# One core, two-layer streaming encoder step: in attention TensorE transposes the tile two steps back before it issues the scores of the new tile

## Chip, cores and metric
One core of a Trainium2 chip. The metric is the time of one execution in device microseconds, the median of several runs. Engine names are those of the profile: PE is TensorE, DVE VectorE, ACT ScalarE, POOL GpSimd, SP SyncE.

## What is computed
One inference step of a two-layer encoder for 1024 prompt frames and 32 sample frames with D = 1024: an mLSTM layer with its MLP, then differential attention over shared keys and values with its MLP. The change touches the attention core alone. It has 8 heads, and each head has two maps:

```python
s = jnp.einsum('bqhcd,bkhcd->bchqk', q, k) * (HD_B ** -0.5)      # c = 2 maps, 64 rows each
allowed = (kpos[None, :] // CHUNK) <= (qpos[:, None] // CHUNK)
p = jax.nn.softmax(jnp.where(allowed, s, NEG_INF), axis=-1)
w = p[:, 0] - lam * p[:, 1]
return jnp.einsum('bhqk,bkhe->bqhe', w, v)
```

Around it stand the dense products: query projection ahead of it, output projection behind it, and the two MLPs, all in three float32r products per block.

## The kernel before
Each engine runs its own hand-written queue, and semaphores join them. A loop over pairs of heads (`att_turn_of_loop`, one on TensorE, one on ScalarE, one on VectorE) goes through 18 tiles per turn: `Tile(q, m)` with `i = m % 9`. Tile i = 0 to 7 has 128 queries and (i + 1) * 128 keys, tile 8 the 32 sample queries and 544 keys. The first head pair (`first`), the two in the middle and the last (`last`) share the code.

A tile goes through these steps; each line number is one of the profile:
- `att_scores` (L757 to L781, TensorE): scores of both maps into PSUM, chunk by chunk and in each chunk map 0, then map 1 (L771), and for tiles 0 to 7 a small matmul with a mask for each map (L780). It waits for `a_exp`: in tiles 0 and 4 to 8 for both exponentials of the tile before, in tiles 1 to 3 for those of the tile before that one, since short tiles use alternating banks.
- `att_max` (L1927, VectorE): the negative maximum of each map (L1929).
- `att_exp` (L1324, ScalarE): exponentials of each map, with sums (L1330; a second record reads the sum).
- `att_share` and `att_combine` (L1899, L1907, VectorE): the factor, and first map + factor * second map (L1909), counted by `a_comb`. VectorE does these for tile m - 1 between and behind the two maxima of tile m.
- `att_turn` (L783 to L792, TensorE): transposes the combined map in blocks of 128 keys (L790) into PSUM banks 4 and 5. It waits for the eviction of the turn before (`a_t`) and for its own combine (`a_comb`).
- `att_turned` (L1339, ScalarE): evicts that to TT (L1344). It is ScalarE's first step of tile m + 2, ahead of the exponentials of that tile.
- `att_values` (L794, TensorE): the product with the values (L804), one tile later, into bank 6.
- `att_take` (L1895, VectorE): copies the output (L1897, OC); VectorE's first step, four tiles later.

In the same queues stand other steps: `att_cache` (L839, TensorE, tile 0: transposes the cached keys), `att_fill` (L821, tiles 2 to 7: twelve matmuls each of the next head's query projection, not in the last head), `att_out` (L808, tiles 6 to 8: transposes the finished output of the head before; ScalarE evicts it at L1337, and the values wait for that since they write the same bank). In tile 0 ScalarE copies the cached keys (L1295) and splits a weight block (L916), and VectorE follows with its part (L1405) ahead of its next copy at L1897. In the last head VectorE and ScalarE also split the input of the output projection (L1507, L1310).

On TensorE tile m is: scores of m, turn of m - 2, output transposes, cache, fill, values of m - 3.

Of the kernel before, what the change touches and what calls it, by code (L numbers as in the profile page):

```python
# [61 lines left out]
def stream_step(nc, x_prompt, x_sample, cache_k, cache_v, state_c, state_n, state_m, w_in, b_i, b_f, g_h, w_out,  # L62
# [3 lines left out]
    with ExitStack() as ctx:  # L66
# [5 lines left out]
        def sem(name):  # L72
            if name not in sems:
                sems[name] = ctx.enter_context(nc.semaphore(name))
            return sems[name]
# [142 lines left out]
        TPT = 2 * (NT + 1)  # L218
# [173 lines left out]
        def _(pe):  # L392
# [364 lines left out]
            def att_scores(t, first):  # L757
                back = 1 if t.i in (0, 4, 5, 6, 7, 8) else 2
                if not (first and t.i < back and t.hp == 0):
                    pe.wait_ge(sem("a_exp"), 2 * t.n + (2 - 2 * back))  # L760
                if t.i == 0:
                    pe.wait_ge(bank_free, 3 * t.h + (RING + G_Q + 3))
                    pe.wait_ge(sem(f"k_in{t.hp}"), 16 * t.h + (32 - 16 * t.hp))
                if t.sample:
                    pe.wait_ge(sem("kc_in"), t.h + 1)
                    pe.sem_inc(sem("sample_step"), 1)
                for c in range(0, t.keys, 512):
                    w = min(512, t.keys - c)
                    for m in range(2):
                        r = slice(64 * m, 64 * m + 64)  # L770
                        mm = pe.matmul(PS[t.f, t.bank(m, c), 0:w], QQ[r, t.hp, t.q0:t.q0 + t.L],  # L771
                                       KK[r, t.hp, t.k0 + c:t.k0 + c + w], start=True,
                                       stop=t.sample or c + w < t.keys, skip_group_check=True)
                        if t.sample and c + w == t.keys:
                            mm.then_inc(sem("a_scores"), 1)
                if not t.sample:
                    w = t.keys - (t.keys - 1) // 512 * 512
                    for m in range(2):
                        r = slice(64 * m, 64 * m + 64)
                        pe.matmul(PS[t.f, t.bank(m, t.keys - 1), w - P:w], MA[r, :], MB[r, :], start=False, stop=True,  # L780
                                  skip_group_check=True).then_inc(sem("a_scores"), 1)  # L781

            def att_turn(t):  # L783

                pe.wait_ge(sem("a_t"), t.n)
                pe.wait_ge(sem("a_comb"), t.n + 1)
                if t.sample:
                    pe.sem_inc(sem("sample_step"), 1)
                for b, K in t.blocks:
                    mm = pe.transpose(PS[0:K, 4 + b // 4, (b % 4) * t.L:(b % 4 + 1) * t.L],  # L790
                                      P0[t.f, t.third, b * P:b * P + K], ident[t.f, t.f])
                mm.then_inc(sem("a_turned"), 1)  # L792

            def att_values(t, first):  # L794

                pe.wait_ge(sem("a_t"), t.n + 1)
                if not (first and t.n < 1):
                    pe.wait_ge(sem("a_oc"), t.n)
                if t.i == 0:
                    pe.wait_ge(sem(f"v_in{t.hp}"), 24 * t.h + (48 - 24 * t.hp))  # L800
                if t.sample:
                    pe.sem_inc(sem("sample_step"), 1)
                for b, K in t.blocks:
                    mm = pe.matmul(PS[t.f, 6, 0:P], TT[0:K, t.par, b, t.f], VV[0:K, t.hp, t.v0 + b, :],  # L804
                                   start=b == 0, stop=b == len(t.blocks) - 1)
                mm.then_inc(sem("a_out"), 1)

            def att_out(h, hp, r, taken):  # L808

                pe.wait_ge(sem("a_oc"), taken)  # L810
                pe.wait_ge(sem("a_on"), h + 1)
                pe.wait_ge(sem("a_otc"), 3 * h + r)
                if r == 2:
                    pe.sem_inc(sem("sample_step"), 1)
                for j in range(4 * r, min(4 * r + 4, NCH)):
                    L = P if j < NT else DEC
                    c = (j % 4) * P
                    mm = pe.transpose(PS[:, 6, c:c + L], OC[0:L, hp, j, :], ident[0:L, 0:L])
                mm.then_inc(sem("a_oT"), 1)

            def att_fill(q, t):  # L821

                s = (t.hp + 1) % 2
                i0 = 12 * FILL.index(t.i)
                g = i0 // 24
                unit0 = G_Q + 3 * (t.hp + 1)
                if i0 == 0:
                    pe.wait_ge(sem("kc_in"), t.h + 1)
                    pe.wait_ge(w_lo, 2 * q + (U_Q + t.hp + 2))
                if i0 % 24 == 0:  # L830
                    pe.wait_ge(bank_free, 6 * q + (RING + unit0 + g))
                for k in range((i0 % 24) // 3, (i0 % 24) // 3 + 4):
                    ws = slice(k * P, k * P + P)
                    mm = three(PS[:, 7, 0:G], WH[:, s, ws], WL[:, s, ws], XH[:, k, grp(g)], XL[:, k, grp(g)],
                               k == 0, k == KB - 1)
                if i0 % 24 == 12:
                    mm.then_inc(mm_done, 1)

            def att_cache(q, t):  # L839

                pe.wait_ge(sem("ck_in"), 32 * q + (16 * t.hp + 16))
                pe.wait_ge(bank_free, 6 * q + (RING + G_Q + 3 * (t.hp + 1)))
                for b in range(4):
                    mm = pe.transpose(PS[:, 7, b * P:b * P + P], CK[:, b, :], ident[:, :])
                mm.then_inc(sem("a_ckT"), 1)

            def att_turn_of_loop(q, first=False, last=False):
                for m in range(TPT + (3 if last else 0)):
                    t = Tile(q, m)
                    if m < TPT:  # L850
                        att_scores(t, first)
                    if m - 2 < TPT and not (first and m < 2):
                        att_turn(Tile(q, m - 2))
                    if m < TPT and t.i in OUT_ROUND and not (first and t.hp == 0):
                        att_out(t.h - 1, 1 - t.hp, OUT_ROUND.index(t.i), t.n - 3)
                    if m < TPT and t.i == 0:
                        att_cache(q, t)
                    if m < TPT and t.i in FILL and not (last and t.hp == 1):
                        att_fill(q, t)
                    if not (first and m < 3):  # L860
                        o = Tile(q, m - 3)
                        if m < TPT and t.i in OUT_ROUND and not (first and t.hp == 0):
                            pe.wait_ge(sem("a_otc"), 3 * t.h + (OUT_ROUND.index(t.i) - 2))
                        att_values(o, first)

            pe.wait_ge(sem("att_set"), ATT_SET)
            att_turn_of_loop(0, first=True)
            with pe.Fori(1, NPAIR - 1) as q:
                att_turn_of_loop(q)
            att_turn_of_loop(NPAIR - 1, last=True)  # L870

            def out_behind(k):
# [1208 lines left out]
```

## Time and profile before
| | us |
|---|---|
| median of 3 runs | 2846.2 |
| lowest, highest run | 2845.55, 2850.4 |
| profiled execution | 2850.09 |
| its span | 2847.6 |
| TensorE busy (share of the span) | 2680.3 (94%) |
| VectorE, ScalarE busy | 1302.6 (46%), 759.7 (27%) |
| mean granted TensorE clock | 0.972 |

A row of the timeline reads: start in us, duration in us, engine, line, operation, tiles written and read, shapes, count; in square brackets the engine's idle time before it and what ended that. Records of one line that follow each other are merged into one row. Each float32 matmul shows as two records.

### The profile page before, as it was taken

How to read it: one execution, taken by the hardware profiler on the slowest of the kernel's cores; microseconds unless marked ns; L12 is line 12 of the kernel's file. 1: busy time of each engine (PE TensorE's matmuls, PEld its weight loads, DVE VectorE, ACT ScalarE, POOL GpSimd, SP SyncE). 2: the span in 40 equal slices, each digit the busy share in tenths (PEclk: the TensorE clock that was granted, in tenths of full speed). 3: DMA queues.
4: the chain of work that ended last, by engine and by line, in shares of the span. 5: the costliest groups of instructions: out<-in, count | busy, mean ns of one | idle time of the engine just before them, and what ended most of it. 6: DMA issues, size and time to landing. Idle time of an engine off the chain costs nothing.

```text
span 2847.6 us, 43534 instructions
## 1 busy us (share of the span) xinstructions
PE 2680.3 (94%) x17021; PEld 2578.9 (91%) x17021; DVE 1302.6 (46%) x2371; ACT 759.7 (27%) x1418; POOL 241.5 (8%) x251
## 2 busy tenths in 40 slices
PE   7998887989999999999899899988999999999998
PEld 6998886989999999998899777767989999999997
DVE  5323555573333333337422566665573333333336
ACT  4102443341111111114211445554331111111113
POOL 0000000010011001110000000000011011100110
PEclk8999987999999999999999999999999999999999
DMA  3224542111111111111232221121111111111111
GB/s 109 96 96 122 121 112 87 45 38 45 45 45 48 47 44 44 44 45 45 81 108 83 83 68 53 60 84 31 30 45 45 45 45 51 44 44 44 44 45 69
DMA packets 253168, 176.58 MB, mean 62 GB/s; under 512 B 14408, under 2 KB 242208, under 8 KB 253072
## 3 DMA queue, kind: packets, MB, share of 16 engines
q1 hardware_dynamic: 172352, 109.57, 12.9%
q10 hardware_dynamic: 80720, 65.69, 7.8%
q8 instruction: 65, 1.06, 0.2%
q14 instruction: 31, 0.25, 0.0%
HBM read 141.05 MB, written 34.12 MB: 62 GB/s over the span
## 4 chain that ended last, share of the span: by engine, by line
PE 72%; issue 16%; DVE 7%; ACT 4%; POOL 1%; DMA 0%; ACTq 0%; SPq 0%; POOLq 0%; DVEq 0%
PE PS L397 22%; PE PS L398 21%; PE PS L399 21%; PE PS L771 3%; ACT P L1330 2%; PE PS L804 2%; PE PS L790 1%; DVE Y L1436 1%; DVE XL L1428 1%; DVE AS L1929 1%; DVE SQ L1458 1%; DVE X L1438 1%; DVE SQ L1449 1%; PE PS L449 0%; DVE WL L1405 0%
## 5 line engine op out<-in xcount | busy, mean ns | idle before, releaser
L397 PE MATMUL PS<-XH,WH 128*128 128x352 f32 x2976 | 983.7, 331 | 28.5 <-DVE STG L1721 16.2
L399 PE MATMUL PS<-XH,WL 128*128 128x352 f32 x2976 | 967.3, 325 | 0.0
L398 PE MATMUL PS<-XL,WH 128*128 128x352 f32 x2976 | 967.2, 325 | 0.0
L397 PEld LDWEIGHTS PS<-XH,WH 128*128 128x128 f32 x2976 | 569.5, 191 | 33.9 <-DVE STG L1721 14.0
L398 PEld LDWEIGHTS PS<-XL,WH 128*128 128x128 f32 x2976 | 570.6, 192 | 0.0
L399 PEld LDWEIGHTS PS<-XH,WL 128*128 128x128 f32 x2976 | 568.9, 191 | 0.0
L397 PE MATMUL PS<-HH,WH 128*128 128x352 f32 x1440 | 468.1, 325 | 0.0
L399 PE MATMUL PS<-HH,WL 128*128 128x352 f32 x1440 | 466.7, 324 | 0.0
L398 PE MATMUL PS<-HL,WH 128*128 128x352 f32 x1440 | 464.6, 323 | 0.0
L916 ACT ACTIVATE WH<-WR 128x1024 fp32r<-128x1024 f32 x184 | 193.9, 1054 | 772.3 <-PE PS L399 592.0
L1405 DVE TENSOR_TENSOR WL<-WR,WH 128x1024 fp32r<-128x1024 f32 x184 | 226.3, 1231 | 235.5 <-ACT WH L916 235.5
L1829 DVE TENSOR_TENSOR Y<-Y,PS 128x352 f32<-128x352 f32 x288 | 149.9, 520 | 313.8 <-PE PS L399 312.9
L2015 POOL TENSOR_TENSOR M<-MT 128x352 f32<-128x352 f32 x192 | 184.1, 960 | 1179.4 <-DVE MT L1809 1179.4
L1809 DVE SCALAR_TENSOR_TENSOR MT<-PS,RB 128x352 f32<-128x352 f32 x192 | 100.6, 524 | 389.4 <-PE PS L399 379.7
L397 PEld LDWEIGHTS PS<-HH,WH 128*128 128x128 f32 x1440 | 271.7, 189 | 0.0
L398 PEld LDWEIGHTS PS<-HL,WH 128*128 128x128 f32 x1440 | 270.9, 188 | 0.0
L399 PEld LDWEIGHTS PS<-HH,WL 128*128 128x128 f32 x1440 | 269.8, 187 | 0.0
L1193 ACT ACTIVATE HH<-MT 128x352 fp32r<-128x352 f32 x192 | 95.6, 498 | 542.6 <-DVE MT L1809 542.4
L1582 DVE TENSOR_TENSOR STG<-PS,RB 128x352 f32<-128x352 f32 x93 | 48.2, 523 | 191.7 <-PE PS L399 191.6
L1929 DVE TENSOR_REDUCE AS<-PS 128x1 f32<-128x128 f32 (+5 forms) x144 | 107.6, 748 | 52.9 <-PE PS L780 47.2
L804 PE MATMUL PS<-VV,TT 128*128 128x128 f32 (+2 forms) x656 | 91.7, 287 | 24.7 <-DVE OC L1897 13.2
L1330 ACT ACTIVATE P<-PS,AS 128x128 f32<-128x128 f32 (+5 forms) x144 | 105.5, 738 | 28.2 <-DVE AS L1929 24.3
(231 smaller groups left out, 2278.9 us busy)
## 6 DMA issues: line engine op xcount, KB each, us to landing
WR<-in_w_up SPq DMA_DIRECT2D x64, 512.0 KB, 4.0
WR<-in_w_down SPq DMA_DIRECT2D x64, 512.0 KB, 3.4
proj_s<-STG ACTq DMA_DIRECT2D x24, 528.0 KB, 2.7
WR<-in_w_in_a SPq DMA_DIRECT2D x24, 512.0 KB, 3.8
CH<-proj_s ACTq DMA_DIRECT2D x8, 1024.0 KB, 11.7
WR<-in_w_kv SPq DMA_DIRECT2D x16, 512.0 KB, 3.8
out<-OT ACTq DMA_DIRECT2D x16, 512.0 KB, 3.3
OG<-proj_s ACTq DMA_DIRECT2D x8, 528.0 KB, 4.6
```

The costliest lines, as they stand in the source:

```text
L397: pe.matmul(out, lh, rh, start=start, stop=False)
L398: pe.matmul(out, lh, rl, start=False, stop=False)
L399: return pe.matmul(out, ll, rh, start=False, stop=stop)
L804: mm = pe.matmul(PS[t.f, 6, 0:P], TT[0:K, t.par, b, t.f], VV[0:K, t.hp, t.v0 + b, :], start=b == 0, stop=b == len(t.blocks) - 1)
L916: act.activation(WH[:, s, :], WR[:, s, :], ACT.Copy).then_inc(w_hi, 1)
L1193: act.activation(HH[:, m, grp(g)], MT[:, n % 2, :], ACT.Square).then_inc(sem("h_hi"), 1)
L1330: act.activation(t.first_map() if m == 0 else t.second_map(), t.score(m), ACT.Exp, bias=t.number(m), accum_out=t.total(m)).then_inc(sem("a ...
L1405: dve.tensor_tensor(WL[:, s, :], WR[:, s, :], WH[:, s, :].bitcast(F32), ALU.subtract).then_inc(w_lo, 1)
L1809: dve.scalar_tensor_tensor(MT[:, n % 2, :], PS[:, bank, 0:G], 0.0, RB[:, grp(g)], ALU.max, ALU.mult)\
L1829: dve.tensor_tensor(y, y, PS[:, 3 * b + g, 0:G], ALU.add).then_inc(bank_free, 1)
L1929: dve.tensor_reduce(t.number(m), t.score(m), AX, ALU.max, negate=True).then_inc(sem("a_max"), 1)
L2015: pool.tensor_tensor(M2[:, n % 2, :], MT[:, n % 2, :], MT[:, n % 2, :], ALU.mult)\
```

## The change
In TensorE's loop the statement that issues the turn of tile m - 2 moves ahead of the statement that issues the scores of tile m. Nothing else changes.

```diff
             def att_turn_of_loop(q, first=False, last=False):
                 for m in range(TPT + (3 if last else 0)):
                     t = Tile(q, m)
+                    if m - 2 < TPT and not (first and m < 2):
+                        att_turn(Tile(q, m - 2))
                     if m < TPT:
                         att_scores(t, first)
-                    if m - 2 < TPT and not (first and m < 2):
-                        att_turn(Tile(q, m - 2))
                     if m < TPT and t.i in OUT_ROUND and not (first and t.hp == 0):
                         att_out(t.h - 1, 1 - t.hp, OUT_ROUND.index(t.i), t.n - 3)
```

## Rows read from the trace of the kernel before
**Rows 1.** The page's first part: busy us, share of the span and instructions by engine.
```profile
PE 2680.3 (94%) x17021; PEld 2578.9 (91%) x17021; DVE 1302.6 (46%) x2371; ACT 759.7 (27%) x1418; POOL 241.5 (8%) x251
```
**Rows 2.** By stretch, heads 5 and 6: length, busy us (instructions) by engine, granted clock, DMA.
```profile
1812.60:1856.60 44.00, 40.94 (x299) 33.63 (x298) 29.36 (x62) 23.07 (x56) 1.79 (x1) 1.00 0.20 61
1856.60:1902.00 45.40, 42.35 (x297) 35.13 (x296) 29.35 (x62) 23.07 (x56) 1.79 (x1) 0.96 0.19 60
```
**Rows 3.** Waits of TensorE in head 4: waiting line, releaser, us in total, times, longest.
```profile
PE PS L804 <- ACT SQ L1337: 1.0, 1, 1.0
...
PEld PS L771 <- ACT P L1330: 1.0, 4, 0.3
```
**Rows 4.** Timeline of head 4: combines in tiles 4 to 8, scores one tile later.
```profile
1789.05 0.74 DVE L1909 SCALAR_TENSOR_TENSOR P<-P,AS 128x512 f32<-128x512 f32 x1
1790.11 1.56 PE L771 MATMUL PS<-KK,QQ 64*128 64x512 f32 x8
1793.99 0.88 DVE L1909 SCALAR_TENSOR_TENSOR P<-P,AS 128x640 f32<-128x640 f32 x1
1795.15 1.77 PE L771 MATMUL PS<-KK,QQ 64*128 64x512 f32 x8
1799.51 1.01 DVE L1909 SCALAR_TENSOR_TENSOR P<-P,AS 128x768 f32<-128x768 f32 x1
1801.16 1.99 PE L771 MATMUL PS<-KK,QQ 64*128 64x512 f32 x8
1805.99 1.14 DVE L1909 SCALAR_TENSOR_TENSOR P<-P,AS 128x896 f32<-128x896 f32 x1
1807.90 1.11 PE L771 MATMUL PS<-KK,QQ 64*32 64x512 f32 x8 [0.25 <-ACT P L1330]
1810.60 1.26 DVE L1909 SCALAR_TENSOR_TENSOR P<-P,AS 128x1024 f32<-128x1024 f32 x1
1812.62 0.49 PE L771 MATMUL PS<-KK,QQ 64*128 64x128 f32 x4
```
**Rows 5.** Timeline, tile 0 of head 5: the turn behind its scores, and the next step.
```profile
1813.26 1.09 PE L790 MATMUL PS<-ident,P 128*128 128x128 f32 x8
1814.19 0.60 PE L844 MATMUL PS<-ident,CK 128*128 128x128 f32 x4
```
**Rows 6.** Timeline of head 5: from the eviction in tile 0 to the values in tile 1.
```profile
1813.88 0.27 DVE L1929 TENSOR_REDUCE AS<-PS 128x1 f32<-128x128 f32 x1
...
1814.39 1.08 ACT L1344 ACTIVATE TT<-PS 128x512 f32<-128x512 f32 x2 [2.02 <-PE PS L790]
...
1815.70 0.38 ACT L1330 ACTIVATE P<-PS,AS 128x128 f32<-128x128 f32 x1
...
1818.78 0.28 DVE L1897 COPY OC<-PS 128x128 f32<-128x128 f32 x1
...
1819.21 1.02 PE L804 MATMUL PS<-VV,TT 128*128 128x128 f32 x7 [1.61 <-DVE OC L1897]
```
**Rows 7.** Timeline of TensorE in head 0, tile 2: scores, and the first turn.
```profile
1596.00 0.89 PE L771 MATMUL PS<-KK,QQ 64*128 64x384 f32 x4
...
1600.01 0.30 PE L790 MATMUL PS<-ident,P 128*128 128x128 f32 x1 [2.90 <-DVE P L1909]
```
**Rows 8.** TensorE by stretch: length, busy us (instructions), granted clock, DMA.
```profile
1602.00:1605.00 3.00, 3.00 (x15) 0.73 0.91 256
...
1863.00:1866.00 3.00, 2.85 (x13) 0.50 0.56 162
```
**Rows 9.** Timeline of the last head: end of the chain of combines, scores and turns.
```profile
1944.04 1.15 DVE L1909 SCALAR_TENSOR_TENSOR P<-P,AS 128x896 f32<-128x896 f32 x1
...
1945.71 1.11 PE L771 MATMUL PS<-KK,QQ 64*32 64x512 f32 x8 [0.90 <-ACT P L1330]
...
1948.41 1.26 DVE L1909 SCALAR_TENSOR_TENSOR P<-P,AS 128x1024 f32<-128x1024 f32 x1
...
1950.34 1.04 PE L790 MATMUL PS<-ident,P 128*128 128x128 f32 x8
```

## The prediction
> **What bounds the kernel now.** I read the page first: TensorE is busy for 94% of the span, so the question is what its idle time near the change is worth [rows 1]. Then the table by stretch, cut at the scores of each tile 0: a head of attention is nine tiles and lasts 44.0 us, of which TensorE is busy 40.9, VectorE 29.4 and ScalarE 23.1; some heads last 45.4 us at a lower granted clock [rows 2]. The change acts in eight such heads and nowhere else.
>
> Third, the waits of TensorE in one middle head. Its idle time of about 3 us is in three places: 1.0 us over four tiles for the exponentials, ahead of the scores of tiles 4 to 7, with another 0.25 at tile 8; 1.0 us at tile 8 for ScalarE's eviction of the previous head's output; and 1.6 us at tile 1, ahead of the values, for a VectorE copy [rows 3, 4, 6]. Heads 1 to 6 show the same. The first two look like idle time that a turn could fill.
>
> Fourth, the timeline of that head: when does the combine end, without which a turn cannot start? In tile 7 it starts at 1805.99 and lasts 1.14 us, so it ends at 1807.13, 0.8 us before the scores of tile 8 start (1807.90) [rows 4]. Today's turn follows those scores and never feels it. Today's limit is the exponentials; the combine is close behind.
>
> **The change part by part.** Two statements change places. Nothing is added or removed: the same transposes, score and mask matmuls, waits and DMAs, and the two score maps were already issued alternately, which costs nothing and brings nothing. No DMA and no statement of SP, ScalarE, VectorE or GpSimd moves. What moves is the wait of the turn for the combine (and for the eviction of the turn before it): it now stands ahead of the scores on TensorE's queue. Behind it are queued the scores, the output transposes, the fill of the next query projection and the values; VectorE's maximum of the new tile waits for the scores.
>
> *New wait, tiles 4 to 8 and the next tile 0.* In tile m the scores end later by the length of one turn, because it now precedes them. Maximum, share, maximum and combine hang on the scores, so the combine also ends that much later. Eight transposes take 1814.19 - 1813.26 = 0.93 us, 0.116 us per block of 128 keys [rows 5]; the turn inside tile m has m - 1 blocks. From the end of a VectorE result to TensorE's start I take 0.15 us, from the copy that ends at 1818.78 + 0.28 = 1819.06 and the values at 1819.21 [rows 6]. So the next turn starts at (end of combine) + (turn) + 0.15, and I compare it with the time at which the scores start there today [rows 4]:
> tile 5: 1789.79 + 0.35 + 0.15 = 1790.29 against 1790.11, +0.18;
> tile 6: 1794.87 + 0.46 + 0.15 = 1795.48 against 1795.15, +0.33;
> tile 7: 1800.52 + 0.58 + 0.15 = 1801.25 against 1801.16, +0.09;
> tile 8: 1807.13 + 0.70 + 0.15 = 1807.98 against 1807.90, +0.08;
> tile 0: 1811.86 + 0.81 + 0.15 = 1812.82 against 1812.62, +0.20.
> Together +0.9 us per head. The wait for exponentials goes, and a wait for the combine that is slightly longer takes its place. The shorter wait at tile 8 (the turn's eviction now runs beside the scores) saves nothing: the turn of tile 0 waits for the combine anyway. Bounds: if all hand-overs took 0.05 us, +0.4; if each took 0.25, +1.4. Tiles 1 to 3 have cover: long values and fills precede their turns, and combines of short maps; I take 0 for them.
>
> *Old wait, tile 1.* The values wait there for a chain that begins at tile 0: eviction of the eight-block turn (ScalarE, from 1814.39, 1.08 us), two exponentials, cache copy, weight split on ScalarE and VectorE, copy, values at 1819.21 [rows 6]. Counted from 1814.19, where scores and turn are both done [rows 5], the second exponential starts at 1815.70, 1.51 us on. In the new order the eviction starts when the turn ends and runs beside the scores; then the second maximum is last: it ends at 1813.88 + 0.27 = 1814.15, which is 0.89 after the scores' end at 1813.26, so the exponential could start 0.92 us after both are done. The chain is 0.59 us earlier and the 1.6 us wait becomes 1.0. Bounds: 0 (a link that I don't see) to 0.65 (if the second maximum came a little sooner, too).
>
> *Sum.* Heads 1 to 6: 0.9 - 0.6 = +0.3 each, +1.8. Head 0 has no old wait of tile 1 to shorten: +0.9. Besides, its tile 2 issues scores at 1596.00 and then waits 2.90 us for the first combine, until 1600.01 [rows 7]; the new order puts these scores (with their masks 1600.01 - 2.90 - 1596.00 = 1.1 us) behind that wait, so they lose their cover: +1.1 at the full clock, up to 2.1 because the stretch behind the wait runs partly at 1.2 GHz (granted clock 0.73 in 1602 to 1605) [rows 8]. I take 1.1, as the slow stretch should end at the same time. Head 7 has no fill, and from tile 1 to 6 VectorE has a split of the next phase's input in each tile ahead of its maximum, so delayed scores mostly hide. It gains the 0.6 at tile 1; at its end the scores of tile 8 go from 1945.71 to 1944.04 + 1.15 + 0.15 + 0.81 = 1946.15, the last long combine from 1949.67 to 1950.11, and its turn could start at 1950.26 where it starts at 1950.34 today [rows 9]: no loss by itself, some 0.3 with what tile 7 carries in. I take -0.3 (bounds -0.6 and +0.6). Total: 1.8 + 0.9 + 1.1 - 0.3 = +3.5 us.
>
> A rule of the Trainium skill speaks on the hand-over (Advanced Engine Details and Errata, Network/Comms): a sequencer reads a semaphore's value in 50 to 100 ns. The row has 0.15 us behind a VectorE result. By the page's figure the five waits of a head would together be some 0.4 us shorter and, as an estimate, the sum about +0.7 us; I go by the row.
>
> **Against which time.** The profiled execution took 2850.1 us with a span of 2847.6; the median of the runs is 2846.2 and one of them took 2850.4. I read that spread as the clock: in heads 1, 2 and 6 it falls behind the 1.6 us wait of tile 1 (granted 0.50 in 1863 to 1866 [rows 8]) and the head takes 45.4 - 44.0 = 1.4 us more [rows 2]; three such falls make 4.2. The profiled execution would come to 2853.6 with the same falls, the median to 2846.2 + 3.5 = 2849.7.
>
> **The rivals.**
> *Cover holds (faster).* If the combine, against my sum, came before TensorE is free, then the waits for exponentials (1.3 us), half of that at tile 8 (0.5) and 0.6 at tile 1 would all go: 2.4 us in seven heads, -17, so 2829. For it: today every combine ends 0.3 to 0.8 us ahead of the next scores [rows 4]. Against it: turn and hand-over take 0.50 to 0.96 us, which is more than that in each of the five tiles. It decides where turn plus hand-over is shorter than that lead.
> *Clock (slower).* The new order puts two waits into the 3 us between the scores of tile 8 and the turn of tile 0: about 0.5 for the output eviction (half of today's 1.0, the other half being the turn's own eviction) and 0.7 for the combine (that half and the 0.2 of the sum). If together they act like the 1.6 us wait of tile 1, the clock falls in each of seven heads: 7 x 1.4 = 9.8, so 2859.5. For it: the fall behind a 1.6 us wait in three of seven heads. Against: there are values between the two, and the 1.0 us wait of tile 8 today brings no fall. It decides when the clock falls in four heads or more. The opposite is as near: the wait of tile 1 shrinks to 1.0, and the three falls may go; since the median hardly holds them, that gives 2846 to 2850, inside "same".
> *Longer waits (slower).* All upper bounds: hand-overs of 0.25 (+0.5 in seven heads, 3.5), tile 1 without gain (+0.6 in seven heads, 4.1), head 0 at half clock (+1.0): up to 2858.
> *Short hand-over.* 0.05 us at each wait: 0.5 us less in seven heads, 2846.2. The page's figure above is in favour, the rows are against.
> *Nothing at all.* That the swap has no effect can't be: the turn's wait does change its place. Effects that cancel are the forecast.
>
> **How the numbers follow.** Forecast 2849.7 (+0.1%), chance 0.45, own range 2846.5 to 2851.9; short hand-over or fewer falls of the clock 0.12; cover holds 0.11; clock 0.12; longer waits 0.20. A measurement of this kernel tells about 0.2% from no change, 5.7 us: faster is under 2840.5, slower over 2851.9. Faster 0.11, same 0.57, slower 0.32. The range takes in the short hand-over and all of the longer waits, and leaves out the cover case and the worst of the clock: 2843 to 2858.
>
> **What would show it.** TensorE's waits for the exponentials at the scores are gone, and waits of turns for the combine (VectorE L1909) stand in their place, about 0.2 to 0.5 us each in tiles 5 to 8 and 0.7 at tile 0; the wait of the values for the copy falls from 1.6 to 1.0; ScalarE's wait for the turn is shorter; head 0's wait at its first turn grows to 4 us. A head without a fall of the clock lasts 44.3 us. I am wrong if a middle head is under 43.5 (the combine is not late) or over 45 with the clock at its upper level (a link that I don't see), or if falls of the clock outweigh both.

## The result: slower by 0.31%, and the profile after

| | before | after |
|---|---|---|
| median of 8 runs, us | 2847.9 | 2856.8 |
| lowest to highest, us | 2844.8 to 2854.6 | 2851.9 to 2862.3 |
| ratio after / before, 95% interval | | 1.0031 (1.0019 to 1.0043) |
| profiled execution, span, us | 2850.1, 2847.6 | 2853.8, 2852.0 |
| head 0, us | 40.4 | 44.2 |
| heads 1 to 6, us each (no fall of the clock) | 44.0 | 44.9 to 45.0 |
| last head, us | 53.5 | 54.6 |

A head is counted from its cache transposes (L844) to those of the next, the last one to the first matmul of the output projection (L397). These lengths repeat to about 0.1 us from head to head, while attention as a whole begins at 1585 to 1597 us in the profiles shown here although nothing ahead of it differs; so the heads tell more than the total of one execution.

Three heads of the kernel before (1, 2 and 6) hold a fall of the clock [rows 2, 8]; heads 1 to 6 of the changed kernel hold none, in the one execution of each that was profiled. Counted by heads without a fall, the eight heads cost 3.7 + 6 * 0.98 + 1.0 = 10.6 us more (the 1.0 of the last head includes a lower granted clock, 0.91 against 0.94). The three falls take 4.7 us off that difference, so attention as a whole is 5.9 us longer in these two profiles. The spans differ by 4.4 us, because attention starts 3.8 us earlier in the changed kernel's profile and what follows it takes 2.3 us longer, neither of which the change touches. The medians differ by 8.9.

The table by stretch of the changed kernel, head 4 (columns as in [rows 2]):

```profile
1769.80:1814.80 45.00, 41.90 (x298) 33.59 (x296) 29.17 (x62) 24.19 (x58) 1.79 (x1) 1.00 0.19 59
```

Its waits of TensorE, to be held against [rows 3]:

```profile
PE PS L790 <- DVE P L1909: 1.7, 4, 1.0
PE PS L804 <- DVE OC L1897: 1.0, 1, 1.0
PE PS L804 <- ACT SQ L1337: 0.3, 1, 0.3
```

No scores wait for exponentials any more. Turns (L790) wait for the combine (L1909) instead; the wait for the copy went from 1.6 to 1.0 us and that for the output eviction from 1.0 to 0.3. The timeline of the changed kernel, head 4, shows where; it answers to [rows 4] and [rows 6]:

```profile
1794.06 0.87 DVE L1909 SCALAR_TENSOR_TENSOR P<-P,AS 128x640 f32<-128x640 f32 x1
1795.08 0.74 PE L790 MATMUL PS<-ident,P 128*128 128x128 f32 x5 [0.34 <-DVE P L1909]
...
1811.78 1.26 DVE L1909 SCALAR_TENSOR_TENSOR P<-P,AS 128x1024 f32<-128x1024 f32 x1
1813.19 1.06 PE L790 MATMUL PS<-ident,P 128*128 128x128 f32 x8 [0.96 <-DVE P L1909]
1814.18 0.49 PE L771 MATMUL PS<-KK,QQ 64*128 64x128 f32 x4
...
1819.25 2.02 PE L804 MATMUL PS<-VV,TT 128*128 128x128 f32 x16 [0.96 <-DVE OC L1897]
```

The combine ends at 1794.06 + 0.87 = 1794.93 and the turn starts 0.15 us later; at tile 0 it is 1813.04 and again 0.15 us. TensorE had been idle for 0.34 and 0.96 us by then.

Net of the old waits that they replace, the new waits make the stretches from the values to the next tile 0.76 us longer per head; against that stand 0.73 us saved at tile 1, so together they account for nearly nothing. The 0.97 us of head 4 must come from somewhere else, and it does, from a place where nothing waits. Tile 3 of the changed kernel, with the weight loads (PEld) of TensorE:

```profile
1780.84 0.44 PE L790 MATMUL PS<-ident,P 128*128 128x128 f32 x2
1781.21 0.30 PEld L771 LDWEIGHTS PS<-KK,QQ 64*128 64x128 f32 x4 [0.17 <-issue]
1781.21 1.13 PE L771 MATMUL PS<-KK,QQ 64*128 64x512 f32 x4
```

and of the kernel before, where the fill follows the same turn:

```profile
1783.06 0.44 PE L790 MATMUL PS<-ident,P 128*128 128x128 f32 x2
1783.23 0.19 PEld L397 LDWEIGHTS PS<-XH,WH 128*128 128x128 f32 x1
1783.26 0.41 PE L397 MATMUL PS<-XH,WH 128*128 128x352 f32 x1
```

The same two transposes are followed by the next matmul after 0.20 us in the old order and after 0.37 us in the new one. In the new order the weight load of the scores starts 0.17 us after the last load has ended, and no engine is named as its releaser; in the old order the fill's load starts while the transposes run. Segment by segment (turn, scores, masks, what follows, fill) the new order takes +0.16, +0.22, +0.17, +0.17, +0.14, +0.13 us in tiles 2 to 7, -0.03 in tile 8 and +0.12 in tile 0: 1.08 us per head. I call this the order cost. With the 0.76 and -0.73 above and -0.14 from shorter values in tiles 1 and 3 it makes the 0.97.

The order cost has an opposite on the other side of the turn. Where values give way to scores, as in tile 3 of the kernel before, the load of the scores isn't started early either, although nothing waits:

```profile
1781.78 0.30 PEld L771 LDWEIGHTS PS<-KK,QQ 64*128 64x128 f32 x4 [0.20 <-issue]
```

Values that give way to a turn, as in tile 2 of the changed kernel, let its load start 0.11 us ahead of its matmul:

```profile
1776.01 0.14 PEld L790 LDWEIGHTS PS<-ident,P 128*128 128x128 f32 x1
1776.12 0.27 PE L790 MATMUL PS<-ident,P 128*128 128x128 f32 x1
```

So the 1.08 is gross. From the start of one group's last matmul to the start of the next group's first, values to scores take 0.20 us and values to turn 0.11. In tile 2 the values before it are 0.09 us shorter for that, and the net cost is 0.07; in tile 3, which has the values of the sample tile before it, nothing comes back and it is the full 0.22. In tiles 5 to 8 the new waits hide this gain.

### The profile page after: what moved, and what is told of

Read it like the earlier page. It is cut to its first block, busy times and chain, and to the rows that moved or that the text cites. A ratio compares the mean times of both kernels' runs of the same rounds, so it can differ in the third digit from the quotient of the medians.

```text
span 2852.0 us, 43534 instructions
## 1 busy us (share of the span) xinstructions
PE 2682.6 (94%) x17021; PEld 2572.5 (90%) x17021; DVE 1300.9 (46%) x2371; ACT 767.2 (27%) x1418; POOL 241.5 (8%) x251
## 3 DMA queue, kind: packets, MB, share of 16 engines
q8 instruction: 66, 1.08, 0.2%
## 4 chain that ended last, share of the span: by engine, by line
PE 71%; issue 16%; DVE 10%; ACT 2%; DMA 1%; POOL 1%; SPq 0%; ACTq 0%; DVEq 0%; POOLq 0%
PE PS L397 21%; PE PS L398 21%; PE PS L399 21%; PE PS L771 3%; DVE AS L1929 2%; PE PS L790 1%; DVE P L1909 1%; DVE Y L1436 1%; PE PS L804 1%; DVE XL L1428 1%; DVE SQ L1458 1%; DVE X L1438 1%; DVE SQ L1449 1%; PE PS L449 0%; PE PS L780 0%
## 5 line engine op out<-in xcount | busy, mean ns | idle before, releaser
L397 PE MATMUL PS<-XH,WH 128*128 128x352 f32 x2976 | 982.7, 330 | 29.5 <-DVE STG L1721 16.7
L397 PEld LDWEIGHTS PS<-XH,WH 128*128 128x128 f32 x2976 | 568.0, 191 | 38.7 <-DVE STG L1721 14.8
L397 PE MATMUL PS<-HH,WH 128*128 128x352 f32 x1440 | 468.2, 325 | 0.0
L397 PEld LDWEIGHTS PS<-HH,WH 128*128 128x128 f32 x1440 | 271.7, 189 | 0.0
L1794 DVE TENSOR_TENSOR HL<-M,HH 128x352 fp32r<-128x352 f32 x192 | 101.9, 531 | 13.6 <-POOL M L2015 13.6
```

The source lines that it names most:

```text
L397: pe.matmul(out, lh, rh, start=start, stop=False)
L1794: dve.tensor_tensor(HL[:, m, grp(g)], M2[:, n % 2, :], HH[:, m, grp(g)].bitcast(F32), ALU.subtract)\
```

## The experiments

Two theories of the loss were set against each other: W, the turn's wait for the combine, which is late because VectorE does it behind both maxima; and O, the order cost just shown. The clock is a third.

**1. The combine earlier, in the changed kernel** (`after_early`). VectorE's share and combine of tile m - 1 move ahead of the maxima of tile m, into the time in which VectorE waits for the scores.

```diff
 def att_turn_of_loop(q, first=False, last=False):     # VectorE
+    if m - 1 < TPT and not (first and m < 1):
+        att_share(Tile(q, m - 1))
+        att_combine(Tile(q, m - 1))
     if m < TPT:
         ...
         att_max(t, 0)
-    if m - 1 < TPT and not (first and m < 1):
-        att_share(Tile(q, m - 1))
-    if m < TPT:
         att_max(t, 1)
-    if m - 1 < TPT and not (first and m < 1):
-        att_combine(Tile(q, m - 1))
```

> The changed kernel, but VectorE does share and combine of tile m-1 ahead of both maxima of tile m instead of between and behind them, in the time in which it waits for the scores. Theory W (the loss is the turn's wait for the combine, which VectorE's order makes late): the waits of turns for the combine, 1.7 us in a middle head of the changed kernel, go to under 0.2 us, and a head falls from 44.9 to about 43.2 us; over eight heads the time falls below the kernel before by 4 to 6 us. Theory O (transposes ahead of scores cost TensorE time where nothing waits): the segment from the fill of tile 2 to the fill of tile 3, where TensorE has no wait, stays at 5.10 us against 4.89 before. A third possibility, that another wait is right behind the combine: the head stays above 44.5 us.

Measured: 2837.4 us, ratio to the kernel before 0.9957 (0.9941 to 0.9974), and by the medians 0.7% faster than the change alone. Head 4 by stretch, and its waits:

```profile
1757.80:1800.10 42.30, 40.84 (x300) 33.39 (x296) 30.02 (x63) 23.37 (x58) 1.79 (x1) 1.00 0.20 63
```
```profile
PE PS L804 <- DVE OC L1897: 1.0, 1, 1.0
PE PS L804 <- ACT SQ L1337: 0.3, 1, 0.3
```

No turn waits for a combine any more, and the head falls from 45.0 to 42.3 us, 0.9 further than the waits alone. In tiles 5 to 8 the stretch from the values to the next turn shrinks by 0.33, 0.49, 0.27 and 0.45 us where the profile had shown 0.16, 0.34, 0.11 and 0.29 us of idle time: a wait cost some 0.16 us more than the idle time shown. The time is 10.4 us below the kernel before, where 4 to 6 were expected; in the profiles 4.7 of the difference are the three falls of the clock, of which heads 1 to 6 hold none here. W holds for what waits. The order cost stays: from the fill of tile 2 to the fill of tile 3 it is 5.08 us here, 5.10 in the changed kernel and 4.89 before.

**2. The same edit in the kernel before** (`before_early`).

> The kernel before, with VectorE's share and combine ahead of both maxima. In the old order of TensorE no turn waits for a combine, so theory W gives only what the second exponential gains by an earlier second maximum: the waits for the exponentials fall from 1.3 to some 0.8 us, a head goes from 44.0 to 43.4 to 43.9 us. If it falls as far as the changed kernel with the same edit (43.2), the place of the turn brings nothing by itself.

Measured: 2854.8 us, ratio 1.0027 (1.0011 to 1.0042): slower, which I had not expected. A head without a fall of the clock did get shorter, but by 0.1 to 0.2 us only; the loss is in the last head, 62.3 us against 53.5. Head 5 and the last head by stretch (for the last head busy time of TensorE alone, then granted clock):

```profile
1805.10:1848.90 43.80, 40.86 (x299) 33.59 (x297) 29.78 (x63) 22.64 (x56) 1.79 (x1) 1.00 0.20 61
```
```profile
1892.80:1955.10 62.30, 45.67 (x264) 0.78 0.19 61
```

VectorE in that last head, tile 5 to 6:

```profile
1918.94 1.32 DVE L1507 SCALAR_TENSOR_TENSOR XL<-STG,GN,XH 128x1056 fp32r<-128x1056 f32 x1 [0.52 <-ACT XH L1310]
1920.18 0.28 DVE L1897 COPY OC<-PS 128x128 f32<-128x128 f32 x1
1920.38 0.15 DVE L1902 RECIPROCAL AS<-SM 128x1 f32<-128x1 f32 x1
1920.57 0.22 DVE L1904 SCALAR_TENSOR_TENSOR AS<-SM,AS,lam 128x1 f32<-128x1 f32 x1
1920.82 0.89 DVE L1909 SCALAR_TENSOR_TENSOR P<-P,AS 128x640 f32<-128x640 f32 x1
1921.62 1.82 DVE L1929 TENSOR_REDUCE AS<-PS 128x1 f32<-128x768 f32 x2
```

Here VectorE has no spare time ahead of the maxima: share and combine (1920.38 to 1921.62, 1.24 us) stand between the split (L1507) and the maxima, which feed the exponentials; behind these ScalarE does its part of the next split (L1310), for which VectorE's split waits. The lower clock explains little of the 8.8 us: in experiment 6 the last head has 0.84 and takes 54.4. So an edit that is free in seven heads is paid in the eighth. And the early combine without the moved turn brings almost nothing in a head: each needs the other.

**3. The change in tile 0 alone** (`only0`; lines from L850 on are numbered 3 higher).

```diff
+    ahead = m < TPT and t.i in (0,) and not (first and m < 3)
+    if ahead:
+        att_turn(Tile(q, m - 2))
     if m < TPT:
         att_scores(t, first)
-    if m - 2 < TPT and not (first and m < 2):
+    if not ahead and m - 2 < TPT and not (first and m < 2):
         att_turn(Tile(q, m - 2))
```

> The turn ahead of the scores in tile 0 of each head alone; in tiles 1 to 8 as before. Theory W: the scores of tile 8 aren't delayed, so the combine for this turn ends at its old time, 0.8 us before the old start of the scores, and the turn does not wait; the chain to the values of tile 1 is 0.6 us earlier. Head 44.0 to 43.4 us, time 3 to 4 us below the kernel before. Theory O: 0.1 us less gain. If the turn waits as in the changed kernel (0.96 us), the head is 44.0 or more.

Measured: 2836.5 us, ratio 0.9963 (0.995 to 0.9976). Head 4 by stretch, and the combine, the turn of tile 0 and the values of tile 1 in its timeline:

```profile
1763.50:1806.80 43.30, 40.88 (x298) 33.56 (x296) 29.37 (x62) 23.23 (x58) 1.80 (x1) 1.00 0.20 62
```
```profile
1803.31 1.26 DVE L1912 SCALAR_TENSOR_TENSOR P<-P,AS 128x1024 f32<-128x1024 f32 x1
...
1805.23 1.04 PE L790 MATMUL PS<-ident,P 128*128 128x128 f32 x8
...
1811.27 2.02 PE L804 MATMUL PS<-VV,TT 128*128 128x128 f32 x16 [0.96 <-DVE OC L1900]
```

The combine ends at 1804.57, the turn starts at 1805.23 without a wait, and the wait at tile 1 is 1.0 us instead of 1.6. A part of the change, at one tile in nine, is worth 0.7 us a head. The time fell by 11.2 us where 3 to 4 were expected: the heads at equal clock give 4.9 (0.4 and 0.6 of it in head 0 and the last), and in the profile another 4.7 are the falls of the clock, which heads 1 to 6 don't hold here. The same turn costs a wait of 0.96 us when the scores of tile 8 have been put off as well.

**4. The change in tiles 1, 2 and 3 alone** (`only123`; the diff of 3 with `t.i in (1, 2, 3)`).

> The turn ahead of the scores in tiles 1, 2 and 3 alone, where the combine is long done. Theory W: no new wait, a head stays at 44.0 us within 0.1. Theory O: the segment from the fill of tile 2 to the fill of tile 3 grows from 4.89 to 5.10 us as in the changed kernel and that of tile 4 with it, a head takes 44.2 to 44.4 us.

Measured: heads of 44.4 us where the clock holds. There is one run, of 2842.3 us, which lies inside the spread of the kernel before (2838.7 to 2855.3) and tells nothing by itself. Head 3 by stretch (its bounds are rounded to 0.1 us), to be held against [rows 2]:

```profile
1717.90:1762.20 44.30, 41.06 (x298) 33.55 (x297) 29.30 (x63) 22.98 (x56) 1.79 (x1) 1.00 0.19 61
```

No turn waits in these heads, and they take 0.4 us more: O holds beside W. The segments of tiles 2 and 3 take +0.14 and +0.20 us (0.37 us from turn to scores in tile 3, as in the changed kernel), the values before tile 2 are 0.09 shorter, and the other 0.17 is a new wait of the scores of tile 4 for the exponentials of tile 3, which are later behind later scores.

**5. The change in tiles 4 to 8 alone** (`only4to8`).

> The turn ahead of the scores in tiles 4 to 8 alone. Theory W and O: the waits for the combine in tiles 5 to 8 and the order cost in tiles 4 to 7 as in the changed kernel, +1.0 us; the output wait at tile 8 0.6 us shorter; no wait of a turn at tile 0, since the scores stand ahead of it: a head of 44.3 to 44.6 us. If tiles 4 to 8 alone bring the whole loss, 44.9 us.

Measured: heads of 44.7 to 44.9 us where the clock holds; there is one run, of 2859.8 us. The waits of TensorE in head 3 (L1912 is the combine, L1900 the copy, L1333 the exponentials):

```profile
PE PS L804 <- DVE OC L1900: 1.6, 1, 1.6
PE PS L790 <- DVE P L1912: 0.8, 3, 0.3
PE PS L771 <- ACT P L1333: 0.7, 1, 0.7
PE PS L804 <- ACT SQ L1340: 0.3, 1, 0.3
```

It is 0.3 above my middle: at tile 0 no turn waits, as expected, but the scores do, 0.7 us for the exponentials of tile 8. So the chain through tile 8 is late through its exponentials, too, if less than through its combine (0.96 us in the changed kernel), and it costs whichever of the two stands first on TensorE. The range was missed; heads 1 to 3, with 44.8 to 44.9, lie at the alternative.

**6. The change in tile 8 alone** (`only8`).

> The kernel before, with the turn ahead of the scores in tile 8 alone. The wait of the values for the output eviction falls from 1.0 to some 0.4 us, and the turn of tile 0 stays behind its scores, which cover the later combine: a head of 43.3 to 43.5 us against 44.0. If the delay of the combine costs at tile 0 what it does in the changed kernel, 43.9 us or more.

Measured: heads of 43.4 to 43.5 us where the clock holds, as expected, but 44.9 to 45.2 us in four of the heads 1 to 6; there is one run, of 2848.3 us. Heads 4 and 5 by stretch (busy time of TensorE alone, then granted clock):

```profile
1767.10:1812.30 45.20, 42.31 (x298) 0.96 0.19 59
1812.30:1855.70 43.40, 40.77 (x298) 1.00 0.20 62
```

A gain of 0.5 us per head at one place, and falls of the clock of 1.7 us in most heads: they are worth more than the edit, but they come in the kernels that keep the 1.6 us wait of tile 1 (this one, the kernel before, the experiments 2, 4 and 5: 11 of their 30 heads 1 to 6), and none came in the 36 such heads of the changed kernel and of the experiments 1, 3, 7 and 8, where that wait is 1.0 to 1.2 us. That is one profiled execution of each kernel; why some heads with the longer wait hold a fall and others don't stays open.

**7. Both edits, and tiles 1 to 3 in the old order** (`mix_early`), **and tiles 8 and 0 alone with the early combine** (`e08_early`).

> VectorE's share and combine ahead of both maxima, and the turn ahead of the scores in tiles 0 and 4 to 8 alone; in tiles 1 to 3 the old order. If the order cost (some 0.4 us per head in tiles 1 to 3, seen where no wait stands) and the waits for the combine are two separate terms, a head goes from 42.3 us (both edits in all tiles) to 41.9 us and the time some 3 us below that kernel. If the two are one effect, the head stays at 42.3 us.

> VectorE's share and combine ahead of both maxima, and the turn ahead of the scores in tiles 8 and 0 alone, where it shortens the waits of the values (for the output eviction at tile 8, for the copy at tile 1). From 43.8 us a head with the old order of TensorE: 0.6 us less at each of the two places, 42.6 us. If the gain lies in tiles 4 to 7 (waits for the exponentials), the head stays above 43 us.

Measured: `mix_early` 2831.1 us, ratio 0.9947 (0.9929 to 0.9964), head 42.1; `e08_early` 2834.7 us, ratio 0.9957 (0.9941 to 0.9974), heads 1 to 6 42.0 to 42.3. Head 4 of the first:

```profile
1749.20:1791.30 42.10, 40.64 (x300) 33.37 (x296) 29.99 (x63) 23.50 (x58) 1.79 (x1) 1.00 0.20 64
```

Of the 0.4 us expected from tiles 1 to 3, 0.2 came, which fits the 0.25 that remains there when the wait of tile 4 in experiment 4 is left out. And moving the turn in tiles 4 to 7 is worth nothing once the combine is early (42.1 in both); the two places that pay are tiles 8 and 0. My figure of 42.6 for `e08_early` was too high. Against head 5 of experiment 2, tile 1 gives the 0.6 expected, but tile 8 gives 1.2 in place of 0.6: 0.76 from its first matmul to the values, and 0.42 in the values ahead of it, since the turn there, unlike the scores (0.27 us of idle time), does not wait for the exponentials.

**8. The last head in VectorE's old order** (`best`: `mix_early` in heads 0 to 6; in the last head the old VectorE order and the turn ahead in tile 0 alone).

> Heads 0 to 6 as in the kernel with the turn ahead of the scores in tiles 0 and 4 to 8 and VectorE's combine ahead of the maxima; in the last head, which has no fill, the old order on VectorE and the turn ahead of the scores in tile 0 alone. In the last head VectorE's own chain (split of the next phase's input, copy, maxima) sets the pace, and share and combine ahead of the maxima lengthen it: that head took 57.5 us with the early combine, 53.0 with the old VectorE order and the turn ahead in tile 0. If that is the cause, it goes back to 53.0 us and the time falls by 4 to 5 us, to some 2827. If the lower clock of the last head is the cause by itself, it stays above 56 us.

Measured: the last head is 53.1 us against 57.4 in `mix_early`, as expected:

```profile
1884.80:1937.90 53.10, 38.80 (x265) 0.90 0.24 77
```

The time is 2831.5 us, ratio 0.9935 (0.9919 to 0.995). The 4.3 us of the last head don't show in the median, which is that of `mix_early`; the two intervals overlap, and their runs spread over 6 and 10 us, so the comparison can't tell. Both are faster than the kernel before by more than 0.35%.

## Why the prediction was right in direction and short in size

- *Limit now, and where the change acts.* Right: of the three waits named one went (exponentials) and two shrank (output eviction, copy), and the combine took the place of the exponentials. One size was misread. The 1.0 us over four tiles is the standstill of the weight-load track (PEld in [rows 3]); the matmuls were idle there for at most 0.08 us each, which is why the timeline shows no idle time at the scores of tiles 5 to 7 [rows 4], and why the three places add up to more than the 3.1 us that a head has (44.0 - 40.9). 0.2 us of each such standstill is there in tile 3, too, where nothing waits: it belongs to the order of the groups and not to the exponentials, and the cover case counted it as a gain.
- *New wait, tiles 4 to 8 and 0.* Right within 0.15 us each. Forecast +0.18, +0.33, +0.09, +0.08, +0.20; measured as the growth of the stretch from the start of the values (at tile 8 of the output transposes) to the next tile +0.11, +0.25, +0.03, +0.03, +0.34: 0.76 against 0.88. The hand-over of 0.15 us was met at the waits read above. The Trainium skill (Advanced Engine Details and Errata, Network/Comms) gives 50 to 100 ns for the reading of a semaphore alone; the whole hand-over here was longer.
- *Old wait, tile 1.* Right: 0.59 forecast, the wait fell by 0.65 (1.61 to 0.96) in head 5 and by 0.73 (1.69 to 0.96) in head 4.
- *"Two statements change places. Nothing is added."* This is the step that failed. I let the turn have the same length wherever it stands, and took its neighbours as free. Behind a turn the scores' weight load isn't started early, and behind the masks the fill's isn't either, while in the old order the fill's load overlapped the turn. That is 1.08 us per head that the sum put at nothing. The other terms of heads 1 to 6 came out 0.4 better than forecast, so these six heads missed by 0.7 each, 4.1 together; head 0 missed by 1.7 and the last head by 1.3, which leads from +3.5 to the 10.6 counted by heads. The rows of before showed half of it: the turn in tile 3 gives way to the fill after 0.20 us, while values give way to scores with a gap of 0.2 us in front of the weight load. I didn't read the weight-load rows.
- *Head 0.* Its first turn was sized right (+1.1 forecast; from the scores of tile 1 to the fill of tile 3 the stretch grew from 10.0 to 11.2 us). From there on it takes +2.5 and not +0.9: the order cost is 0.8 of that, and the waits are 1.7, because I carried head 4's figures over, but head 0 has no output transposes in tiles 6 to 8 that would fill the time until the combine. Timeline of the changed kernel, head 0:

```profile
1596.25 0.40 PE L790 MATMUL PS<-ident,P 128*128 128x128 f32 x1 [3.84 <-DVE P L1909]
...
1628.40 0.95 PE L790 MATMUL PS<-ident,P 128*128 128x128 f32 x7 [0.69 <-DVE P L1909]
...
1633.42 1.07 PE L790 MATMUL PS<-ident,P 128*128 128x128 f32 x8 [1.49 <-DVE P L1909]
```

- *Last head.* Forecast -0.3, measured +1.0, beyond my bound of +0.6. The granted clock is 0.91 there against 0.94 before, so part of it may be the clock; the cause stays open.
- *Clock and run spread.* I read the spread of the runs as falls of the clock in heads 1, 2 and 6. The falls are there, but attention also starts up to 12 us earlier or later in profiles of kernels that are the same up to that point, so that reading was too narrow. The rival of the clock (falls in each head by the two waits around tile 0) did not occur; the opposite did.
- *The rivals.* Cover didn't hold, as argued: the turns waited 0.11 to 0.34 us in tiles 5 to 8 and 0.96 at tile 0. It holds as soon as VectorE does the combine earlier (experiment 1), and then the change is a gain. The result, 0.31% slower, lies in the case with 0.32 and inside the range (2843 to 2858); the likeliest case, within 0.2%, was missed by the order cost and by head 0 and the last head.

## What to carry to other kernels

Before a statement is moved ahead of another on an engine's queue, ask when the last of its inputs arrives and add what the move itself puts off: here the moved turn delayed the scores and thereby its own successor's input (combines that ended 0.3 to 0.8 us early came too late). If the slack is used up, look for the producer's order first: work that an engine can do while it waits for the moved step (the combine) turns the same move from a loss into a gain, though the stage in which that engine has no slack must keep the old order. And read the weight-load rows on both sides of a moved group of matmuls: a neighbour whose load isn't hidden cost 0.1 to 0.2 us in most tiles here, with no wait to show for it, and part of that came back where the group moved to.

## What the hardware showed that was not expected

The weight load of a matmul on 64 partitions (scores) behind transposes on 128 started only 0.17 us after the loads before it were done, together with its matmul; the load of a 128-partition float32r matmul behind the same transposes started 0.03 us ahead of its matmul while these ran. In heads 1 to 5 of both kernels this goes with the number of partitions (rows). Where it changes between two groups and nothing waits, and the last matmul is 128 wide, the next group's first matmul starts 0.20 us after the last one's: values or turn to scores (128 to 64), masks to turn, fill, output or cache transposes (64 to 128). Where it stays at 128, it starts after 0.03 us (turn to fill) to 0.11 us (values to turn, turn to output or cache transposes). float32 and float32r stand on both sides, so the type does not decide it. No run varied the number of partitions alone, so this is what the rows have in common and not a tested cause. The Trainium skill (TensorE: Matmul & The Clock Gate, Part 3, The mechanism) says that a weight load is pulled ahead of matmuls in flight where it targets row groups that don't conflict with theirs, or the background weight buffer. The trace agrees for the scores, whose rows the transposes use; the fill's load covers the same rows as the transposes and did overlap them, so the row group alone doesn't decide, and no row shows which buffer a load goes to.
